# Projection weights on two DMA queues, cache pages paced by the chunks, and a smaller memory scan footprint

**Trace summary.** The page is one execution under the profiler, slowest core; times in us unless marked ns, Lnnn a source line. Parts: engine busy times, 40 slices in busy tenths (PEclk is TensorE's granted clock), DMA queues, the critical chain, the costliest instruction groups (busy, mean ns, idle before and its releaser), DMA issues.

```text
span 2759.3 us, 27121 instructions
## 1 busy us (share of the span) xinstructions
PE 2447.8 (89%) x8853; PEld 1522.5 (55%) x8853; DVE 1493.1 (54%) x2370; ACT 351.2 (13%) x773; POOL 907.5 (33%) x889
## 2 busy tenths in 40 slices
PE   9999989999999999999997778776999597777777
PEld 7877778358766678888885233332434143323333
DVE  3499997713322223012377877884554665555543
ACT  2111000012222210001112101111011011111110
POOL 1122221100122210000056565655544564455542
PEclk9999999999999999999998999998989899999999
DMA  6599995754799975447398999999999999999998
GB/s 224 192 385 375 364 357 211 299 198 156 246 355 346 349 251 186 137 140 257 122 362 339 422 416 417 419 412 421 421 408 422 414 414 414 418 417 421 421 422 372
DMA packets 269027, 919.23 MB, mean 333 GB/s; under 512 B 15738, under 2 KB 122322, under 8 KB 199892
## 3 DMA queue, kind: packets, MB, share of 16 engines
q0 software_dynamic: 122448, 725.64, 65.5%
q1 hardware_dynamic: 146468, 192.20, 20.5%
HBM read 909.08 MB, written 8.72 MB: 333 GB/s over the span
## 4 chain that ended last, share of the span: by engine, by line
PE 47%; DMA 28%; DVE 12%; POOL 7%; issue 5%; ACT 0%; SPq 0%; DVEq 0%; POOLq 0%; ACTq 0%
DMA sb_bregion<-in_peer_u_dram,sb_ring 13%; PE ps L802 13%; PE ps L695 11%; PE ps L814 6%; DMA sb_wring<-in_w_in_dram 6%; PE ps L687 4%; PE ps L789 4%; DMA sb_mkv<-in_peer_u_dram,sb_ring 3%; DMA sb_S<-in_peer_u_dram,sb_ring 3%; DVE sb_bregion L1995 3%; PE ps L1051 3%; PE ps L902 2%; DVE sb_mkv L1995 2%; DMA sb_bregion<-in_peer_v_dram,sb_ring 1%; POOL sb_bregion L556 1%
## 5 line engine op out<-in xcount | busy, mean ns | idle before, releaser
L1051 PE MATMUL ps<-sb_wring,sb_ring 128*128 128x512 f32 x992 | 454.3, 607 | 85.3 <-DMA sb_wring<-in_peer_v_dram,sb_ring 84.7
L695 PE MATMUL ps<-sb_hT,sb_wring 128*128 128x264 f32 x1792 | 420.0, 395 | 24.7 <-DMA sb_wring<-in_w_in_dram 24.7
L1995 DVE CUSTOM_DVE_ANT_0 sb_bregion<-sb_bregion,sb_rows 128x2048 f32<-128x2048 f32 x128 | 293.5, 2293 | 214.8 <-DMA sb_bregion<-in_peer_u_dram,sb_ring 207.6
L695 PEld LDWEIGHTS ps<-sb_hT,sb_wring 128*128 128x128 f32 x1792 | 346.0, 195 | 88.7 <-issue 18.1
L1051 PEld LDWEIGHTS ps<-sb_wring,sb_ring 128*128 128x128 f32 x992 | 185.2, 193 | 352.3 <-issue 255.1
L802 PE MATMUL ps<-sb_hT,sb_wring 128*128 128x264 f32 x1536 | 365.5, 389 | 1.6 <-DVEq L1387 1.6
L802 PEld LDWEIGHTS ps<-sb_hT,sb_wring 128*128 128x128 f32 x1536 | 287.1, 190 | 64.9 <-issue 16.4
L1051 PE MATMUL ps<-sb_oreg,sb_ring 128*128 128x512 f32 x496 | 237.7, 630 | 75.3 <-DMA sb_oreg<-in_peer_v_dram,sb_ring 55.4
L1051 PE MATMUL ps<-sb_hT,sb_ring 128*128 128x512 f32 x496 | 231.7, 614 | 54.1 <-DMA sb_hT<-in_peer_v_dram,sb_ring 45.5
L556 POOL DMA_INDIRECT sb_bregion<-in_peer_u_dram,sb_ring x132 | 174.4, 1321 | 219.8 <-DVEq L1387 183.5
L1354 ACT ACTIVATE sb_ring<-sb_ident,sb_ring 128x128 f32<-128x128 f32 x248 | 99.6, 402 | 915.0 <-PE ps L1051 781.0
(11 more groups left out here) (367 smaller groups left out, 2595.6 us busy)
## 6 DMA issues: line engine op xcount, KB each, us to landing
sb_wring<-in_w_in_dram SPq DMA_DIRECT2D x52, 2048.0 KB, 13.6
sb_ring<-in_cache_k_dram POOLq DMA_DIRECT2D x64, 512.0 KB, 7.6
sb_mkv<-in_cache_k_dram POOLq DMA_DIRECT2D x64, 512.0 KB, 7.2
sb_mkv<-in_cache_v_dram POOLq DMA_DIRECT2D x48, 512.0 KB, 7.1
sb_rows<-in_cache_v_dram POOLq DMA_DIRECT2D x47, 512.0 KB, 7.7
sb_wring<-in_w_mem_kv_dram SPq DMA_DIRECT2D x8, 2048.0 KB, 8.4
sb_wring<-in_w_o_dram SPq DMA_DIRECT2D x8, 2048.0 KB, 8.2
sb_S<-in_cache_v_dram POOLq DMA_DIRECT2D x22, 512.0 KB, 7.2
```

Of the source, the lines that this page charges most:

```text
L695: last = mm(ps[:, c, 0:NT], whalf[:, h, k % BC, c * P:(c + 1) * P], rhs[:, k, :], start=(k == 0), stop=(k == KC - 1))
L1051: last = mm(ps[:, 4 * t + q, :], diag[:, k % 4, :], e_slots[v % ER][:, q * 512:(q + 1) * 512], start=False, stop=q_stop, skip_group_check= ...
L1995: st(V.tensor_tensor_reduce(out=u_slots[n % UR], in0=u_slots[n % UR], in1=h2, scale=1.0, scalar=0.0, op0=ALU.mult, op1=ALU.add, accum_out= ...
```

**Old kernel.**

| quantity | value |
| --- | --- |
| median of three runs | 2750.24 us |
| profiled execution | 2760.93 us, span 2759.3 us, mean granted clock 0.967 |
| TensorE, VectorE, ScalarE, GpSimd busy | 89%, 54%, 13%, 33% of the span |
| 100 to 200 us: TensorE busy, granted clock, DMA share | 93.55 us, 0.95, 0.90 (334 GB/s) |
| 200 to 300 us | 96.02 us, 1.00, 0.98 (369 GB/s) |
| 300 to 400 us | 86.09 us, 0.91, 0.98 (366 GB/s) |
| 400 to 500 us | 93.54 us, 0.97, 0.71 (258 GB/s) |
| 600 to 1200 us | TensorE 99% or more, clock 1.00 |
| 1400 us to the end | DMA share 1.00 (409 GB/s) |
| `w_in` halves from 100 to 430 us | 20 issues of 2048 KB, median 16.5 us to landing |
| key pages from 100 to 430 us | 128 issues of 512 KB, medians 7.2 and 7.6 us |

**Computes.**

```python
h = rms_norm(x, norm1_w)
z = h @ w_in                       # 2048 x (7*1024 + 3*2048)
zb, zc, zx, zq, zk, zv, zmq, zg = jnp.split(z, SPLIT_POINTS, axis=-1)
y_c, new_buf = short_conv(zc * zx, conv_buf, conv_w)
...
k_past = cache_k[l][page_table].reshape(DB, -1, N_HEADS, 2, DK)   # samples: 8 x 16 pages of 128 keys
o = diff_attn(q, k_all, v_all, pos, k_pos, lam)
...
kv = rms_norm(mem, mem_norm_w) @ w_mem_kv                         # prompt: memory keys and values
y_mem = mem_attn(qm, mem_k, mem_v).reshape(B, T, CROSS_W) @ w_cross_out
...
x = x + merged @ w_o
x = x + peer_ffn(rms_norm(x, norm2_w), w_peer_q, sub_keys, peer_u, peer_v)   # gathers single rows
```

**Modification.** Every half of `w_in` but the first two is fetched in two parts: SyncE issues row blocks 0 to 3, ScalarE issues blocks 4 to 7 on its own queue, each when the buffer is free; TensorE waits for the second part before the fifth block. The halves of `w_mem_kv` stay with SyncE alone. GpSimd waits, before each group of four key pages, until TensorE has finished a number of chunks that grows by 11 for each 32 pages. The memory scan's samples 2 to 7 now alternate between two pairs in the ring, so that a sample's memory is loaded when the sample two before it is done (before, it was loaded two samples earlier than that), and ScalarE keeps `w_mem_kv` chunks once two samples are scanned. ScalarE does root 3 ahead of chunk 8's wait and not behind it, and root 4 behind chunk 55 and not behind chunk 51.

```diff
-        MEM_PAIR = [2, 3, 0, 1] * 2
+        MEM_PAIR = [2, 3] + [0, 1] * 3
...
+        SPLIT, RESTS = 4, 7 + 6
...
+            def fetch_half(h, src, col, n=BC):
+                sp.dma_start(whalf[:, h, 0:n], src[:, h * BC:h * BC + n, ds(col, 2 * BLK)]).then_inc(w_landed[h], 16)
...
+            stream_halves(8, w_in, 3 * DC, 0, C_QKV, 4, part=SPLIT)
+            stream_halves(6, w_in, 0, H_CONV, C_CONV, 4, part=SPLIT)
             stream_halves(4, w_mem, 0, H_MEM, C_MEM, 2)
...
+            PACE = 11
...
+                pool.wait_ge(s["chunk_full"], i * PACE + (C_QKV + 11 + PACE * (g - 2) // 8))
                 for r in range(4):
                     n = i * 32 + (g * 4 + r)
                     pool.wait_ge(s["kpage_used"], n + 1)
...
                 load_query(b)
-                if b + 2 < TS:
-                    load_memory(b + 2)
+                if b >= 4:
+                    load_memory(b)
...
+            def half_chunk(h, c, rhs, fresh, rest=None):
 
                 for k in range(h * BC, (h + 1) * BC):
+                    if rest is not None and k % BC == SPLIT:
+                        pe.wait_ge(wq_landed[h], rest)
...
+            def fetch_rest(h, col):
+                act.dma_start(whalf[:, h, SPLIT:BC], w_in[:, h * BC + SPLIT:(h + 1) * BC, ds(col, 2 * BLK)]).then_inc(wq_landed[h], 16)
+
+            def first_rest(done, col):
+                act.wait_ge(s["half_full"], done)
+                fetch_rest(0, col)
...
                 with st.loop(n_chunks // 4, 4) as i:
+                    first_rest(i + (c0 // 4 + 1), i * (2 * BLK) + (3 * DC + (c0 // 4 + 1) * 2 * BLK))
                     for q in range(4):
                         act.wait_ge(s["chunk_full"], i * 4 + (c0 + q + 1))
+                        if q == 3:
+                            fetch_rest(1, i * (2 * BLK) + (3 * DC + (c0 // 4 + 1) * 2 * BLK))
...
             act.wait_ge(s["rows_taken"], R_QKV + 8 + 2)
+            root(3, small[:, 3, 0:48])
             for n in range(8):
...
-                if n == 0:
-                    root(3, small[:, 3, 0:48])
...
             conv_chunks(0, 5)
+            conv_chunks(5, 1)
             root(4, small[:, 3, 0:60])
-            conv_chunks(5, 1)
-
-            act.wait_ge(s["token_done"], 2 + 2 * TS)
+
+            act.wait_ge(s["token_done"], 2 + TS + 2)
```

More of the change, by code:

```diff
@@ L220, in build @@
         s = {n: sem(n) for n in names}
-        pq_landed = {n: sem(f"pq_landed{n}") for n in (0, 3)}
+        wq_landed = [sem(f"rest_and_pq_landed{i}") for i in range(NR)]
+        pq_landed = {0: wq_landed[0], 3: wq_landed[1]}
         w_landed = [sem(f"w_landed{i}") for i in range(NR)]
@@ L307, in fetch, with stream_halves @@
                 sp.dma_start(wring[:, r], src[:, :, ds(col, BLK)]).then_inc(w_landed[r], 16)
-            def fetch_half(h, src, col):
-                sp.dma_start(whalf[:, h], src[:, h * BC:(h + 1) * BC, ds(col, 2 * BLK)]).then_inc(w_landed[h], 16)
-            def stream_halves(n, src, col, h0, c0, chunks):
+            def fetch_half(h, src, col, n=BC):
+                sp.dma_start(whalf[:, h, 0:n], src[:, h * BC:h * BC + n, ds(col, 2 * BLK)]).then_inc(w_landed[h], 16)
+            def stream_halves(n, src, col, h0, c0, chunks, part=BC):
                 if c0:
                     sp.wait_ge(s["half_full"], h0)
-                fetch_half(0, src, col)
+                fetch_half(0, src, col, part if c0 else BC)
                 if c0:
                     sp.wait_ge(s["chunk_full"], c0)
-                fetch_half(1, src, col)
+                fetch_half(1, src, col, part if c0 else BC)
                 with sp.Fori(0, n - 1) as i:
                     sp.wait_ge(s["half_full"], i + (h0 + 1))
-                    fetch_half(0, src, i * (2 * BLK) + (col + 2 * BLK))
+                    fetch_half(0, src, i * (2 * BLK) + (col + 2 * BLK), part)
                     sp.wait_ge(s["chunk_full"], i * chunks + (c0 + chunks))
-                    fetch_half(1, src, i * (2 * BLK) + (col + 2 * BLK))
-            stream_halves(8, w_in, 3 * DC, 0, C_QKV, 4)
-            stream_halves(6, w_in, 0, H_CONV, C_CONV, 4)
+                    fetch_half(1, src, i * (2 * BLK) + (col + 2 * BLK), part)
+            stream_halves(8, w_in, 3 * DC, 0, C_QKV, 4, part=SPLIT)
+            stream_halves(6, w_in, 0, H_CONV, C_CONV, 4, part=SPLIT)
             stream_halves(4, w_mem, 0, H_MEM, C_MEM, 2)
@@ L688, in chunk @@
                 last.then_inc(s["chunk_full"], 1)
-            def half_chunk(h, c, rhs, fresh):
+            def half_chunk(h, c, rhs, fresh, rest=None):
                 for k in range(h * BC, (h + 1) * BC):
+                    if rest is not None and k % BC == SPLIT:
+                        pe.wait_ge(wq_landed[h], rest)
                     if fresh:
@@ L700, in four @@
                 def four(i, pair, n0, first):
+                    rest = i * 16 + 16 * (pair - 1) if pair > 1 else None
                     pe.wait_ge(w_landed[0], i * 16 + 16 * pair)
@@ L705, in four @@
                             pe.wait_ge(s["xT_taken"], 8 + c)
-                        last = half_chunk(0, c, rhs, fresh and first and c == 0)
+                        last = half_chunk(0, c, rhs, fresh and first and c == 0, rest if c == 0 else None)
                         if c == 3:
@@ L715, in four @@
                     for c in range(4):
-                        half_chunk(1, c, rhs, fresh and first and c == 0).then_inc(s["chunk_full"], 1)
+                        half_chunk(1, c, rhs, fresh and first and c == 0, rest if c == 0 else None).then_inc(s["chunk_full"], 1)
                         if aside:
@@ L1013, in _ @@
                     if b in (0, 3):
-                        pe.wait_ge(pq_landed[b], 16)
+                        pe.wait_ge(pq_landed[b], 16 * RESTS + 16)
                     elif b in (4, 7):
@@ L1139, in to_stage, with to_rows @@
                         act.sem_inc(s["chunk_taken"], 1)
-            def to_rows(n_chunks, c0, m0, out, col):
-                act.wait_ge(s["rows_taken"], m0 + 2)
+            def to_rows(n_chunks, c0, m0, out, col, last=False):
+                if last is False:
+                    act.wait_ge(s["rows_taken"], m0 + 2)
+                here = 3 * DC + (c0 // 4 + 1) * 2 * BLK
                 with st.loop(n_chunks // 4, 12) as i:
+                    first_rest(i + (c0 // 4 + 1), 0 if last else i * (2 * BLK) + here)
                     for q in range(4):
                         act.wait_ge(s["chunk_full"], i * 4 + (c0 + q + 1))
+                        if q == 3:
+                            fetch_rest(1, 0 if last else i * (2 * BLK) + here)
                         st(A_(zst[:, q % 2, :], ps[:, q, 0:NT], ACT.Copy))
@@ L1157, in _ @@
             act.wait_ge(s["rows_taken"], R_QKV + 8 + 2)
+            root(3, small[:, 3, 0:48])
             for n in range(8):
+                pair, col = 2 + n // 4, 3 * DC + (3 + n // 4) * 2 * BLK
+                if n % 4 == 0:
+                    first_rest(pair + 1, col)
                 act.wait_ge(s["chunk_full"], C_QKV + 8 + n + 1)
+                if n % 4 == 3:
+                    fetch_rest(1, col)
                 st(A_(zst[:, n % 2, :], ps[:, n % 4, 0:NT], ACT.Copy))
                 act.sem_inc(s["chunk_taken"], 1)
-                if n == 0:
-                    root(3, small[:, 3, 0:48])
                 for k in (2 * n, 2 * n + 1):
@@ L1172, in _ @@
                 act.sem_inc(s["rows_taken"], 1)
-            to_rows(16, C_QKV + 16, R_QKV + 16, rows, 2 * DC)
+            to_rows(12, C_QKV + 16, R_QKV + 16, rows, 2 * DC)
+            to_rows(4, C_QKV + 28, R_QKV + 28, rows, 2 * DC + 12 * P, last=True)
             def conv_chunks(i0, n):
                 with st.loop(n, 4) as i:
+                    if i0 + n < 6:
+                        first_rest(i + (H_CONV + i0 + 1), i * (2 * BLK) + (i0 + 1) * 2 * BLK)
                     for q in range(4):
                         act.wait_ge(s["chunk_full"], i * 4 + (C_CONV + 4 * i0 + q + 1))
+                        if q == 3 and i0 + n < 6:
+                            fetch_rest(1, i * (2 * BLK) + (i0 + 1) * 2 * BLK)
                         st(A_(cflat[:, ds(i * (4 * NT) + (4 * i0 + q) * NT, NT)], ps[:, q, 0:NT], ACT.Copy))
```

**After the run.** New time over old: 0.9941, so faster.

The changed kernel takes 2735.48 us (median of five runs, 2730.80 to 2736.13) against 2750.24 us: 14.8 us less, a ratio of 0.9941 with a 95% interval of 0.9921 to 0.9961, all of it below 1. The traced execution took 2730.80 us with a span of 2729.2 us; it is the shortest of its five, while the traced one of before was longer than all five timed ones of before.

A forecast was written before the change was run, and what follows sets the result against it. Late weights hold up TensorE until 594 us, with VectorE the second bound. Of 41 us that could go, 6, 2 and 4 us were deducted, leaving a 29 us gain: 2721 us predicted, range 2711 to 2737 us.

The forecast's parts named there:

- What bounds the kernel: Up to 594 us, TensorE held up by late weights; VectorE second bound; after 600 us TensorE, then DMA, stay full.
- The 41 us that could go: TensorE before the gates: 24.7 us of w_in waits, 6.5 us on w_mem_kv, about 10 us of lost clock.
- The 6 us left on `w_in`: TensorE's w_in waits and clock loss: 6 us stay, because both streams together still nearly fill the DMA engines.
- The 2 us left on `w_mem_kv`: TensorE's w_mem_kv wait: 2 us stay, because it meets the memory loads and stores again.
- The 4 us for VectorE: Memory scan and roots: VectorE's slack nearly gone with TensorE some 35 us earlier; 4 us of stall.
- Two queues and pacing: Weight fetches before the gates: two queues and pages held to 32 per 11 chunks should shift DMA share towards weights.
- A slower outcome through starved pages: Starved pages end the scan 45 us late, VectorE holds TensorE before the gates: about 2760 us; slower given 0.05.

**Why the prediction was right in direction and too large in size.**

The main cause of the measured 14.8 us is the second queue: fetching half of every `w_in` half on ScalarE's queue took TensorE's waits for these weights from 24.7 us in one trace of the old kernel, and 16.4 us in another, to 2.7 us. With the same parts, pacing, memory scan and roots, but both parts on SyncE's queue, the waits were 15.8 us and the kernel took 2750.18 us, as long as the old one on the same chip (ratio 0.9993, 0.9973 to 1.0013). The second queue hardly moved the median landing of the second parts (14.4 us against 15.0 us on one queue); it took away the late landings, the longest taking 15.8 us and not 20.1 us. The smaller footprint of the memory scan is what lets the gain through: without it TensorE, now early, waited 16.7 us for ScalarE at the fifth memory chunk, and 2747.70 us were left (ratio 0.9977).

1. **What bounds the kernel: right.** It was said that late weights hold TensorE up until the gates, that the waits cost clock on top, and that the gain would reach the end. The stretch behind the projections hardly moved: from the first `W_o` chunk to the end the old kernel took 1520.4 us and the new one 1521.2 us, and in all eight traces, those of the experiments among them, it lay between 1520.4 and 1524.3 us.

2. **The 41 us that could go: the term that was mis-sized.** It was read from one trace, of an execution that took 2760.93 us where the median was 2750.24 us. A second execution of the same kernel, at 2750.31 us, waited 22.8 us for weights and not 31.2, and finished the projections at 581.21 us and not at 593.89 us. In it, the clock lost behind four waits comes to about 8 us (16 records in 5.51 us for 3.73; 32 in 9.07 for 7.39; 320 in 73.47 for some 71.5, by 128 in 28.75 undisturbed; 224 memory records in 99.39 for 96.5, by 96 in 41.36). So some 31 us stood there in an execution at the median, not 41. The rest of the old trace's extra 10 us is that execution's own.

3. **The 6 us left on `w_in`: a little too much.** 2.7 us of waits stayed, and no record behind them was slower: 128 records took 28.75 us.

4. **The 2 us left on `w_mem_kv`: too little, and the largest miss beside the first.** These halves stay on SyncE's single queue, and they were waited for as before, 8.0 us against 6.4 and 6.5 us. Behind the 6.09 us wait 64 records took 29.98 us where 27.6 us are undisturbed, so the term is about 10 us. The wait moved along with the memory loads and the stores of keys and values: the new trace issues those from 465 to 470 us, and the late half stops TensorE at 483.8 us; in the old kernel's first trace it was 471 to 476 us and 489.7 us. That these transfers make it late fits, but no run took them away.

5. **The 4 us for VectorE: not needed.** No wait for VectorE or ScalarE appears at the memory chunks. The memory scan ended at 523.9 us, and the last memory chunk was kept at 563.28 us, directly behind TensorE.

6. **Two queues and pacing, said in one breath: half wrong.** The queue alone brought the `w_in` waits to 0.7 us. The pacing alone made the old kernel 36 us slower (2788.71 against 2752.35 us): weights were as late as before, and the pages, tied to late chunks, finished 40 us later. Without the pacing the changed kernel took 2731.63 us, ratio to the old one 0.9929 (0.9906 to 0.9952), which is not told apart from the full change's 0.9941 (0.9921 to 0.9961). The pages could spare the share: with the queue alone they landed in medians of 8.2 and 7.8 us against 7.2 to 7.6 us, and the sums behind their scan began at 427.2 us, against 426.5 and 427.6 us in the two traces of the old kernel.

With the second trace of the old kernel the sum closes: 22.8 us of waits less 10.7 left, and about 8 us of clock less 2.4 left, make some 18 us; the projections end 18.1 us earlier (581.21 to 563.08 us). The rest is the draw of the executions: the traced new one is 4.7 us below its median (2730.80 and 2735.48 us). Where the other executions of the new kernel lose those 4.7 us was not traced. The forecast of 2721 us lay 14 us low; 2735.48 us lies inside its range of 2711 to 2737 us by 1.5 us, and that was in part luck: the gain was set too high by 10 us in the waits and by 8 us at `w_mem_kv`, and the deductions of 6 and 4 us, too large by 3.3 and 4 us, took some of that back.

A slower outcome through starved pages, the strongest case against, is real: it is what pacing does without the queue. With the queue the chunks come in time and so do the pages.

On the queue the traces and the Trainium skill differ in one place and agree in another. In the page "DMA: Bandwidth & Descriptors", the section "Issuing engines are not separate DMA queues" states that starting transfers from several engines only saves the sequencer's time to initiate them. The two kernels that differ only in the queue of the second part, with 15.8 and 2.7 us of waits, say more than that: while another queue keeps the engines full, a second queue brings the late weights in earlier. In the new kernel's profile the second parts also stand as a queue of their own, q10 with 27.26 MB, which the old kernel's profile does not have. The section "Queues, rings and completion order" of the same page states that each DMA engine takes turns between the queue rows that have work; that is the direction that these runs show.

The two moved roots, square roots that ScalarE takes for VectorE, were not tried alone. With root 3 done earlier the page scan starts 9 to 13 us earlier (first product at 115.02 us, and at 117.14 us without the pacing, against 126.55 to 128.13 us in three traces with root 3 in its old place); root 4 behind the last convolution chunk holds VectorE up by 12.49 us when the pages are not paced. So the two moves may partly undo each other; no run shows what they are worth in time.

**What to carry to other kernels.**

When a stream that TensorE needs competes with another stream on full DMA engines, put part of it on a second queue, and test that against the same parts on one queue. Do not tie the competing stream to the progress of the engine that is being starved before the starving is cured: it delays both. Before sizing a gain from waits in a trace, compare the traced execution's time with the median, and look for the next wait, here PSUM banks held until a scan has ended, that an earlier TensorE runs into.

**What the runs showed of the hardware.**

Which queue carries a transfer decided how early it landed, with the same bytes, parts and engines: parts on two queues left 2.7 us of waits, on one queue 15.8 us, and the longest landing of a second part was 15.8 us with two queues and 20.1 us with one. Executions of one kernel differ by far more in this contended stretch than behind it: two traces of the old kernel were 12.7 us apart at the end of the projections, and only 2.0 us apart over the 1520 us that follow. And a short wait can cost more than its length: behind a 3.81 us wait 16 records took 6.78 us, 3.05 us more than undisturbed, with a granted clock of 0.54 from 151.9 to 158.4 us, close to the lower of the two levels (1.2 of 2.4 GHz). Not every wait does: 32 records behind a 2.27 us wait in the same trace took 7.39 us, as long as behind waits of 0.24 and 1.21 us.
